# Squares of neighbouring chunks added on VectorE ahead of the sums over the partitions

## What was changed

Five of the norms (mix, ple, e, f2 in all windows, x from the third window on) get a step on VectorE: chunks 2j and 2j+1 of the squares are added in bf16, in place, into chunk 2j. TensorE then adds up the four chunks 0, 2, 4 and 6. The sums fin, pool, ssm, and x of the first two windows stay as they were. The additions are put into VectorE's program at the places that the diff shows, behind waits for the squares that they read, and TensorE waits for each of them.

```diff
--- before.py
+++ after.py
@@ -72,7 +72,7 @@
     fq = {key: q for q, key in enumerate(ffns)}
 
 
-    tiles, sums = {}, {}
+    tiles, sums, pair_nr = {}, {}, {}
 
     def number(*keys):
         for key in keys:
@@ -80,6 +80,8 @@
 
     def number_sum(key):
         sums[key] = len(sums)
+        if key[0] in ("e", "f2") or (key[0] == "x" and key[1] > 1):
+            pair_nr[key] = 4 * len(pair_nr)
 
 
     rm_nr, rf_nr, hm_nr = {}, {}, {}
@@ -287,6 +289,8 @@
         hnM_ready = sem("hnM_ready")
         m_full = sem("m_full")
         m_free = [sem("m_free%d" % b) for b in range(3)]
+        pair_done = sem("pair_done")
+        ffn_pair = sem("ffn_pair")
         s_full = sem("s_full")
         s_free = sem("s_free")
         rt_F = sem("rt_F")
@@ -384,6 +388,14 @@
             def add_up(src, k, n):
                 return pe.matmul(psum[:, 7, :], lhsT=onesb[:], rhs=src[:, k, :], start=k == 0, stop=k == n - 1)
 
+            def add_up_pairs(key, src, done, n0):
+                begin_sum(key)
+                for j in range(4):
+                    pe.wait_ge(done, n0 + j + 1)
+                    ins = add_up(src, 2 * j, 7)
+                    if j == 3:
+                        ins.then_inc(s_full, 1)
+
             def product(key, lhs, rhs, n):
                 for k in range(n):
                     ins = pe.matmul(bank(key), lhsT=lhs(k), rhs=rhs[:, k, :], start=k == 0, stop=k == n - 1)
@@ -470,11 +482,7 @@
                 ins.then_inc(s_full, 1)
 
             def sum_ple(v):
-                begin_sum(("ple", v))
-                pe.wait_ge(d_sq, 8 * fq[(v, 2)] + 8)
-                for k in range(8):
-                    ins = add_up(sqF, k, 8)
-                ins.then_inc(s_full, 1)
+                add_up_pairs(("ple", v), sqF, ffn_pair, 4 * fq[(v, 2)])
 
             def ple_gate(v, m):
                 blk = ("gate%d" % (m // 4), v)
@@ -517,18 +525,10 @@
                 product(("O", w, m), lambda k: slot_of(blk)[:, ((m % 4) * 8 + k) * 128:((m % 4) * 8 + k + 1) * 128], yT, 8)
 
             def sum_mixed(w):
-                begin_sum(("f2", w))
-                for k in range(8):
-                    pe.wait_ge(o_sq, 8 * w + k + 1)
-                    ins = add_up(sqM, k, 8)
-                ins.then_inc(s_full, 1)
+                add_up_pairs(("f2", w), sqM, pair_done, pair_nr[("f2", w)])
 
             def sum_mix(w):
-                begin_sum(("mix", w))
-                pe.wait_ge(d_sq, 8 * fq[(w, 1)] + 8)
-                for k in range(8):
-                    ins = add_up(sqF, k, 8)
-                ins.then_inc(s_full, 1)
+                add_up_pairs(("mix", w), sqF, ffn_pair, 4 * fq[(w, 1)])
 
             def ssm_in(w, s):
                 if s == 0:
@@ -576,6 +576,9 @@
                 product(("P", w, mt), lambda k: slot_of(("win_pool", w))[:, (mt * 8 + k) * 128:(mt * 8 + k + 1) * 128], hnM, 8)
 
             def sum_x(xw):
+                if xw > 1:
+                    add_up_pairs(("x", xw), sqF, pair_done, pair_nr[("x", xw)])
+                    return
                 begin_sum(("x", xw))
                 for k in range(8):
                     pe.wait_ge(x_sq, 8 * xw + k + 1)
@@ -590,11 +593,7 @@
                 product(("E", v, mt), lambda k: slot_of(("proj", v))[:, (mt * 2 + k) * 128:(mt * 2 + k + 1) * 128], pT, 2)
 
             def sum_embed(v):
-                begin_sum(("e", v))
-                for mt in range(8):
-                    pe.wait_ge(*freed(("E", v, mt)))
-                    ins = add_up(sqF, mt, 8)
-                ins.then_inc(s_full, 1)
+                add_up_pairs(("e", v), sqF, pair_done, pair_nr[("e", v)])
 
 
             def prologue():
@@ -1344,6 +1343,28 @@
 
                 return dve.scalar_tensor_tensor(out=dst, in0=src, scalar=gain, in1=rstd[:], op0=ALU.mult, op1=ALU.mult)
 
+            def add_pair(src, j, done):
+
+                tt(src[:, 2 * j, :], src[:, 2 * j, :], src[:, 2 * j + 1, :], ALU.add).then_inc(done, 1)
+
+            def last_pair(w, f):
+
+                dve.wait_ge(d_sq, 8 * fq[(w, f)] + 8)
+                add_pair(sqF, 3, ffn_pair)
+
+            def embed_pair(v, j):
+                dve.wait_ge(*freed(("E", v, 2 * j)))
+                dve.wait_ge(*freed(("E", v, 2 * j + 1)))
+                add_pair(sqF, j, pair_done)
+
+            def out_pair(w, j):
+                dve.wait_ge(o_sq, 8 * w + 2 * j + 2)
+                add_pair(sqM, j, pair_done)
+
+            def x_pair(xw, j):
+                dve.wait_ge(x_sq, 8 * xw + 2 * j + 2)
+                add_pair(sqF, j, pair_done)
+
             def ffn(w, f, side):
                 q = fq[(w, f)]
                 for m in range(NM):
@@ -1358,6 +1379,9 @@
                         dve.wait_ge(x_back[dt_], 16 * (w + 1))
                     h = hT[:, w % 2, dt_, :]
                     dve.scalar_tensor_tensor(out=h, in0=dn_bank(dt_), scalar=0.5, in1=h, op0=ALU.mult, op1=ALU.add).then_inc(d_done, 1)
+                    if dt_ in (2, 4, 6):
+                        dve.wait_ge(d_sq, 8 * q + dt_)
+                        add_pair(sqF, dt_ // 2 - 1, ffn_pair)
                 for _ in side:
                     pass
 
@@ -1645,6 +1669,8 @@
 
 
             def front_back(w):
+
+                last_pair(w, 1)
                 yield
 
                 mix_norm(w, 0, 1, 2, 3)
@@ -1707,14 +1733,20 @@
                 for m in (0, 2, 4):
                     mixed_in(w, m)
                     mixed_in(w, m + 1)
+                    if m > 0:
+                        out_pair(w, m // 2 - 1)
                     yield
                 mixed_in(w, 6)
                 mixed_in(w, 7)
+                out_pair(w, 2)
+                out_pair(w, 3)
                 for k in range(8):
                     ffn2_norm(w, k)
 
             def front(i):
                 w, xw = i + 1, i + 2
+
+                last_pair(w, 1)
                 yield
                 yield
 
@@ -1729,14 +1761,20 @@
                 for gi in range(4):
                     pool_sums(w, gi)
                     yield
-                yield
-                yield
+
+                for j in (0, 2):
+                    x_pair(xw, j)
+                    x_pair(xw, j + 1)
+                    yield
 
                 for part in range(3):
                     scan_in(w, part)
-                    yield
-                for r0, r1 in ((0, 11), (11, 22), (22, 32)):
+                    if part == 2:
+                        embed_pair(i, 0)
+                    yield
+                for j, (r0, r1) in enumerate(((0, 11), (11, 22), (22, 32))):
                     scan(r0, r1)
+                    embed_pair(i, j + 1)
                     yield
                 for part in range(4):
                     scan_out(part)
@@ -1750,6 +1788,7 @@
                 v = w - 1
 
                 gelu_cubic(w, 0)
+                last_pair(v, 2)
                 yield
 
                 gelu_out(w, 0)
@@ -1803,17 +1842,22 @@
                 yield
                 mixed_in(w, 2)
                 mixed_in(w, 3)
+                out_pair(w, 0)
                 finish(v, 5, 6)
                 yield
                 mixed_in(w, 4)
                 mixed_in(w, 5)
+                out_pair(w, 1)
                 finish(v, 7)
                 yield
                 mixed_in(w, 6)
                 mixed_in(w, 7)
-                yield
-                for _ in range(2):
-                    yield
+                out_pair(w, 2)
+                yield
+
+                out_pair(w, 3)
+                yield
+                yield
 
                 for k in range(8):
                     ffn2_norm(w, k)
@@ -1821,11 +1865,16 @@
 
             def last_embeds():
                 v = LAST - 1
+
+                last_pair(v, 2)
                 yield
 
                 for k in (0, 2, 4, 6):
                     gate_norm(v, k, k + 1)
-                    yield
+                    if k > 0:
+                        embed_pair(v, k // 2 - 1)
+                    yield
+                embed_pair(v, 3)
                 yield
                 yield
 
@@ -1839,6 +1888,13 @@
                 finish(v, 0, 1, 2, 3)
                 yield
                 finish(v, 4, 5, 6, 7)
+                yield
+                yield
+                yield
+
+                for j in range(4):
+                    embed_pair(v + 1, j)
+                    yield
 
             dve.memset(Wc[:], 0.0)
             dve.wait_ge(const_in, 128)
@@ -1876,6 +1932,7 @@
                 ffn(i + 2, 1, back(i + 1))
             ffn(LAST - 1, 2, front_back(LAST))
             ffn(LAST, 2, last_embeds())
+            last_pair(LAST, 2)
             gate_norm(LAST, *range(8))
             for m in range(8):
                 gated(LAST, m)
```

## The program it belongs to

```python
def rmsnorm(x, g):
    y = xf * lax.rsqrt(jnp.mean(xf * xf, axis=-1, keepdims=True) + EPS)
    return (y * g.astype(jnp.float32)).astype(x.dtype)

h = h + FFN_RES * swiglu(rmsnorm(h, ffn1_norm[i]), ...)          # norm "x"
z = rmsnorm(h, mix_norm[i]) @ w_in[i]                            # "mix"
y_ssm = s5_mixer(z[..., :SSM_WIDTH], ...)
y_pool = pool_mixer(z[..., SSM_WIDTH:], ...)
y = jnp.concatenate([rmsnorm(y_ssm, ...), rmsnorm(y_pool, ...)], axis=-1)   # "ssm", "pool"
h = h + y @ w_out[i]
h = h + FFN_RES * swiglu(rmsnorm(h, ffn2_norm[i]), ...)          # "f2"
gate = jax.nn.sigmoid(rmsnorm(h, ple_gate_norm[i]) @ w_ple_gate[i])         # "ple"
emb = rmsnorm(p[i] @ w_ple_proj[i], ple_norm[i])                 # "e"
h = h + gate * emb
return rmsnorm(h, final_norm)                                    # "fin"
```

## Baseline

| | |
|---|---|
| time, median of 3 | 2873.38 us (2860.03 to 3076.12) |
| profiled execution | 2866.45 us, span of the slowest core 2864.8 us |
| TensorE matmul busy | 2562.0 us, 89%, 13216 instructions |
| VectorE busy | 1213.9 us, 42%, 2039 instructions |
| ScalarE busy | 1017.2 us, 36% |
| GpSimd busy | 255.4 us, 9% |
| chain that ended last | TensorE 78%, DMA 9%, VectorE 5%, ScalarE 3% |
| matmuls of the sums (line 385) | 448, in 64 sums |

### Profiler output for the unedited kernel

One profiled execution on the slowest core, in us unless ns is written; L12 is line 12 of the kernel. 1 busy time (PEld: TensorE's weight loads), 2 busy tenths in 40 slices (PEclk: granted clock), 3 DMA queues, 4 the chain that ended last, 5 costly groups with the idle time before them and its releaser, 6 DMA issues.

```text
span 2864.8 us, 37789 instructions; the slowest of 8 cores (2853.5 to 2864.8 us)
## 1 busy us (share of the span) xinstructions
PE 2562.0 (89%) x13216; PEld 1206.1 (42%) x13216; DVE 1213.9 (42%) x2039; ACT 1017.2 (36%) x1489; POOL 255.4 (9%) x214
## 2 busy tenths in 40 slices
PE   3675377899999999999999999999999999989995
PEld 1242143354444544454445444454445444444442
DVE  2771125335533545244533554354533553353322
ACT  4431132333442434232432434242523344223442
POOL 0010000010110003000301003000301020000113
PEclk8887688999999999999999999999999999999998
DMA  8799999354365344645265335544464436423352
GB/s 258 255 210 185 182 187 168 110 188 150 116 200 188 132 154 140 217 149 175 102 202 187 134 131 177 195 154 156 140 202 155 157 114 202 143 96 125 125 166 73
DMA packets 103030, 465.25 MB, mean 162 GB/s; under 512 B 11584, under 2 KB 11968, under 8 KB 70848
## 3 DMA queue, kind: packets, MB, share of 16 engines
q1 hardware_dynamic: 73296, 385.10, 40.5%
q0 software_dynamic: 8096, 24.77, 7.1%
q10 hardware_dynamic: 21456, 52.96, 5.6%
HBM read 451.39 MB, written 58.72 MB: 178 GB/s over the span
## 4 chain that ended last, share of the span: by engine, by line
PE 78%; DMA 9%; DVE 5%; ACT 3%; issue 2%; another core or an unknown queue 1%; POOL 1%; ACTq 1%; SPq 0%; DVEq 0%; POOLq 0%
PE psum L408 37%; PE psum L421 20%; PE psum L389 11%; PE psum L539 4%; DMA sb_hT<-wpack 4%; PE psum L385 3%; DMA sb_e_bf<-wpack 2%; DMA sb_yT<-x 2%; DVE sb_R L1336 1%; PE psum L437 1%; PE psum L439 1%; ACT sb_wslots L972 1%; DMA sb_wslots<-wscratch 1%; DVE sb_R L1597 1%
## 5 line engine op out<-in xcount | busy, mean ns | idle before, releaser
L408 PE MATMUL psum<-sb_hnF,sb_wslots 128*128 128x512 bf16 x5632 | 1291.8, 385 | 78.8 <-DVE sb_hid L1336 51.5
L408 PEld LDWEIGHTS psum<-sb_hnF,sb_wslots 128*128 128x128 bf16 x5632 | 549.6, 99 | 760.2 <-issue 134.5
L421 PE MATMUL psum<-sb_hid,sb_wslots 128*128 128x512 bf16 x2816 | 624.6, 384 | 49.6 <-ACT sb_wslots L972 39.2
L1336 DVE TENSOR_TENSOR sb_hid<-sb_silu_t,psum 128x512 bf16<-128x512 f32 x352 | 242.4, 689 | 888.3 <-PE psum L408 727.9
L421 PEld LDWEIGHTS psum<-sb_hid,sb_wslots 128*128 128x128 bf16 x2816 | 277.5, 99 | 391.4 <-issue 67.6
L880 ACT ACTIVATE sb_silu_t<-psum 128x512 f32<-128x512 f32 x352 | 210.0, 597 | 405.2 <-PE psum L408 389.5
L858 ACT ACTIVATE sb_sqF<-sb_hT 128x512 bf16<-128x512 f32 x200 | 122.7, 627 | 561.0 <-DVE sb_hT L1360 547.6
L1360 DVE SCALAR_TENSOR_TENSOR sb_hT<-psum,sb_hT 128x512 f32<-128x512 f32 x128 | 88.5, 692 | 452.2 <-PE psum L421 452.2
L1906 POOL TENSOR_TENSOR sb_R<-sb_R,sb_rstdE 128x512 f32<-128x512 f32 x64 | 92.1, 1439 | 1372.3 <-DVE sb_R L1527 1372.3
L389 PE MATMUL psum<-sb_hnM,sb_wslots 128*128 128x512 bf16 x768 | 179.0, 386 | 38.4 <-DVE sb_hnM L1345 18.3
L1916 POOL TENSOR_TENSOR sb_sqF<-sb_yT 128x512 bf16<-128x512 f32 x48 | 56.3, 1197 | 883.3 <-PE psum L385 738.6
(11 more groups left out here) (123 smaller groups left out, 1810.0 us busy)
## 6 DMA issues: line engine op xcount, KB each, us to landing
sb_wslots<-wscratch SPq DMA_DIRECT2D x211, 1024.0 KB, 5.1
sb_wslots<-wscratch SPq DMA_DIRECT2D x120, 704.0 KB, 4.6
sb_yT<-x SPq DMA_DIRECT2D x112, 256.0 KB, 6.5
sb_hT<-wpack SPq DMA_DIRECT2D x17, 1024.0 KB, 14.3
sb_hT<-x ACTq DMA_DIRECT2D x64, 256.0 KB, 5.6
out<-sb_hT ACTq DMA_DIRECT2D x64, 256.0 KB, 3.7
wscratch<-wpack POOLq DMA_DIRECT2D x15, 1024.0 KB, 150.2
wscratch<-sb_wslots ACTq DMA_DIRECT2D x13, 1024.0 KB, 10.4
```

The lines of the kernel that those rows point to most:

```text
L408: ins = pe.matmul(up_bank(m, second), lhsT=slot_of(blk)[:, o:o + 128], rhs=hnF[:, k, :], start=k == 0, stop=k == 7)
L421: ins = pe.matmul(dn_bank(dt_), lhsT=slot_of(blk)[:, k * 128:(k + 1) * 128], rhs=hid[:, k, :], start=k == 0, stop=k == NM - 1)
L1336: return dve.tensor_tensor(out=o, in0=a, in1=b, op=op)
```

## Measured

Faster: a run takes 0.71% less time than it did.

The median went from 2873.38 us to 2845.85 us. The ratio to the kernel before is 0.9929, with a 95% interval of 0.9907 to 0.9950: 0.7% faster, some 20 us. The two medians lie 27.5 us apart because they also count runs in which the cores of one die had a lower granted clock; the ratio leaves these out. In the profiled executions the slowest core went from 2864.8 to 2842.1 us and the mean of the eight cores from 2858.9 to 2835.3 us, 23.6 us less. The matmuls taken away are worth 32.9 us, so 9.3 us are missing.

The account below looks back on a forecast made before the run. The prediction took TensorE to bound the kernel where the change acts: 2866 - 33 + 5 = 2838 us from the profiled run, 2845 from the timed median; it took 2840 us, between 2826 and 2858, with 0.96 for within 2%.

Parts of the forecast that it names:

- 152 matmuls at 0.216 us, 32.9 us: In 38 sums on TensorE, halving the matmuls removes 152 at 0.216 us each, 32.9 us off the kernel.
- Almost no new waits inside the windows: Inside the windows, VectorE's 152 additions would cause TensorE almost no new waits; one addition may delay a product some 0.4 us.
- the place that the forecast had named as the tightest: Third scan step, right ahead of the e sum: VectorE is idle only 0.30 us before the next product.
- a bound from a product of the same width: On VectorE, each addition takes at most the 0.69 us of a 512-column product; at most 105 us over the kernel.
- VectorE's in-order queue paces TensorE: Around the 38 sums, four additions cost 2.76 us against 0.86 us saved: +72 us, 2938 us; slower by over 2%: 0.02.
- Where TensorE already waits ... no loss: Where TensorE awaits the last square, an addition adds at most 0.7 us plus a semaphore, but following matmuls take 1.5 us less.
- 5 us taken back as an estimate: Other waits for VectorE, as for the normalised hnM, may grow a little because pairs stand ahead: 5 us added back.

## Looking back

### Why the prediction was right, and where it was not

**The main cause.** The kernel became 0.7% faster (ratio 0.9929, interval 0.9907 to 0.9950; 2873.38 to 2845.85 us) because in the middle windows TensorE is the limit and each matmul of a sum is worth its 0.216 us there, while VectorE has room for the additions. Of the 16 feed-forward blocks, the two that make up one window's worth of work in the middle (a pair of middle blocks, with five sums) went from 314.46 to 310.25 us, 4.21 us less for 20 matmuls, and the twelve blocks from the third to the fourteenth gave 25.2 us in all. Both halves were measured alone: with half the matmuls and no addition a pair took 310.14 us, and with the additions and all eight matmuls 314.38 us.

**The time.** The forecast was 2840 us, between 2826 and 2858, and most likely within 2% either way; 2845.85 us were measured. The nearness of the sum from the median (2873 - 33 + 5 = 2845) is luck, since the kernel gained less than this sum says: it takes 28 us off, and the gain was 23.6 us in the mean of the cores and some 20 us by the ratio.

**152 matmuls at 0.216 us, 32.9 us.** Right as a price: 20 matmuls gave 4.32 us in a pair of middle blocks when nothing else was changed. Trainium skill, "TensorE: Matmul & The Clock Gate", Part 1, gives 215.7 ns from start to start for 512 columns at the full clock; the trace agrees, with 1.73 us for eight.

**"Almost no new waits inside the windows".** Right. VectorE is busy for 44% of the span, and the only new wait of TensorE that shows in a middle window is about 0.1 us at the e sum (the embedding's norm), the place that the forecast had named as the tightest. The additions took 0.42 us each, under the 0.69 us that the forecast had taken as a bound from a product of the same width. With every addition done twice the pair grew by 0.60 us for 8.3 us of additional work. Trainium skill, "VectorE: DVE Perf Modes", in its perf-mode tier table, has tensor_tensor at twice the rate for bf16 in SBUF as for fp32 (1224 and 2293 ns for 2048 elements); at 512 elements this trace shows 0.42 us for bf16 and 0.69 us for the product that reads f32 and PSUM.

**"VectorE's in-order queue paces TensorE", the way to a slower kernel at 2938 us.** It did not happen: the additions alone, with the matmuls left as they were, gave a ratio of 1.0021 (0.9988 to 1.0055).

**"Where TensorE already waits ... no loss", with 5 us taken back as an estimate.** This is the step that failed. The step said that at a sum for which TensorE waits anyway an addition costs nothing, because fewer matmuls follow it, and that other waits for VectorE grow by 5 us in all. At two such sums the first half was right: the mix sum of the last window ended 3.02 us behind the down projection, for 3.63 before, and the last ple sum 2.57 for 3.55. At the ple sum of the last but one window it was wrong. The mean of the cores fell by 23.6 us, so 9.3 us of the 32.9 are missing, not 5: the 5 us were too small a term. And 8.1 of them lie behind the fourteenth block, where six of the sums are worth 5.2 us and the stretch became 2.9 us longer instead. These 8.1 us have two parts:

- 4.7 us come from the additions: with half the matmuls and no additions that stretch took 394.5 us, with them 399.2. The larger part is one addition. The last pair for the ple norm of the last but one window stands, in VectorE's order, behind eight products for the next block, so TensorE waited 5.02 us in front of one matmul and lost the overlap of those products with the block's first matmuls. With this addition moved ahead of them, and nothing else changed, the stretch that holds it (from the end of block 15 to the down projection of block 16) fell from 117.2 to 114.4 us. The forecast had looked at which semaphore the sum waits for, and not at what stands ahead of the addition in VectorE's program at that place.
- 3.4 us do not come from the additions: even without them the six sums gave 1.8 us. At the ple sum of the last but one window TensorE then waits for VectorE's hnF (the normalised input of the next block), so the shorter sum only lets it arrive earlier, and its matmuls ran at a granted clock of 0.59, for 0.80 before: from the f2 sum to the embedding it was 11.1 us, for 11.2. The last ple sum ended 0.9 us sooner, but the 64 gate matmuls took 16.5 us, for 15.7 before, in the mean of the cores. How the 3.4 us divide between waits and clock is not shown.

**The granted clock, left out of the forecast.** Behind such waits TensorE ran at a lower granted clock. These are stretches after the change: the wait at the ple sum, and the matmuls behind it.

```profile
2642.40:2650.30 7.90, 1.79 (x4) 0.46 (x5) 5.72 (x9) 4.02 (x5) 0.00 (x0) 0.54 0.81 324
2650.30:2655.20 4.90, 4.90 (x17) 2.00 (x17) 0.00 (x0) 3.11 (x4) 0.00 (x0) 0.70 0.00 0
```

The clock is 0.54 and then 0.70 of 2.4 GHz, so partly at 1.2 GHz, and 16 matmuls took 5.07 us where 3.62 is usual. In the same way the last window's 64 gate matmuls took 16.57 us after, at a granted clock of 0.84, and 15.45 us before, at 0.90, each time behind a wait of 7.2 to 7.3 us; the sum ahead of that wait had ended 1.0 us sooner after the last down projection than before (2.6 us for 3.6 us, in the slowest core of each), and the slower matmuls took that back. After the change all eight cores had 16.6 us here; before, six had 15.3 to 15.5 and two 16.9. Trainium skill, "TensorE: Matmul & The Clock Gate", Part 1, says that the throttled state is the default one and that activity releases it, with 1.2 and 2.4 GHz as the two states; the granted clock here agrees: in pieces of 2 us around this wait it was 1.00 ahead of it, 0.50 in it and 1.00 again behind the 16 matmuls.

**The rest.** In the middle 1.6 us are missing (26.8 less 25.2). With no addition 0.8 of them are missing too (the twelve blocks gave 26.0 us), and where these go stays open; the wait at the e sum, 0.11 us in each pair of blocks, is most of the other half. The first two blocks gave 0.4 us more than their one sum is worth, which is less than their own variation.

### What to carry to other kernels

Where one engine bounds a long steady stretch and another has room, work moved across was worth nearly its full price here (25.2 of 26.8 us); read that price from the spacing of starts in that stretch, and multiply only by what lies in the stretch. The first and last iterations are a different program: for every moved instruction, ask there what stands ahead of it in its engine's order, because an in-order engine can hold up the consumer for work that the consumer doesn't need yet. Taking matmuls out of a stretch in which TensorE waits anyway gave little here (1.8 of 5.2 us), and can leave it at a lower clock for the matmuls behind.

### What the runs showed of the hardware that was not expected

The clock's fall behind a wait differs between cores that run the same code. At the start of block 15 TensorE waits for the last addition of a mix sum and then runs 48 matmuls. One of the cores that took longer, after the change:

```profile
2444.15 0.38 PE L389 MATMUL psum<-sb_sqF,sb_onesb 128*128 128x512 bf16 x1 [2.00 <-DVE sb_sqF L1335]
2444.49 12.21 PE L420 MATMUL psum<-sb_hnF,sb_wslots 128*128 128x512 bf16 x48
```

The granted clock was 0.89, 0.50 and 0.76 in three pieces of 2 us from 2443.5 us on. The other cores take 10.52 us for the same matmuls, and nothing lies between. After the change three of eight cores had 12.21 us, with one addition moved elsewhere two, with every addition doubled three; before the change, with half the matmuls and no addition, and with the additions and eight matmuls, none. The idle time ahead was 1.74 us without additions, with four matmuls behind it or with eight; 2.0 to 2.2 us with additions and four matmuls; and 1.33 us with additions and eight. So the same wait goes with 1.7 us more on some cores and with nothing on others; what decides between the cores stays open.
